# Two buffers for both experts' down weights, and the triangular solve split between two engines

### What is the reference?

```python
# branch B, per head and chunk: (I + m) is unit lower triangular
m = jnp.where(strict, einsum('nbhik,nbhjk->nbhij', kb, kc) * decay, 0.0)
sol = lax.linalg.triangular_solve(m + jnp.eye(C), rhs, left_side=True, lower=True, unit_diagonal=True)
...
x = x + (g_a * o_a + g_b * o_b + g_c * o_c) @ p['w_o']
# 32 experts in 4 groups, two per token, 1024 -> 512 -> 1024
gate = einsum('td,edf->tef', t, w_exp_gate[gi])
up   = einsum('td,edf->tef', t, w_exp_up[gi])
act  = silu(gate) * up * combine[:, gi, :, None]
y    = y + einsum('tef,efd->td', act, w_exp_down[gi])
...
y = rmsnorm(x + y, norm_final)
```

### What was edited?

- Columns 15 to 30 of the solve run on VectorE, in the same gaps, ahead of that engine's other work there; the transposed copy follows the last column on VectorE. The clearing of the merge buffers moves one gap earlier.
- The plain inverse has its own semaphore from the transposed one. The first `m_load` is issued right behind the store of the plain inverse; for the first chunk the lower factor `t_lo` is loaded first, the upper one after the transposed store.
- The down weights have two buffers for each expert of a pair. The second set lies over `x1` and `x_res` (regions M and CQ), the small buffers of the passes move elsewhere. Pair 1's down weights are requested once `x1` has been transposed; later ones two pairs ahead of their buffer's reuse. The last pair's down weights wait for no down product of pair 14.
- `yt` is five separate tiles in other places; the read-back waits for `oh_mm` (a product behind the last gate products) instead of `quarter_mm` (the first quarter of the last down products).

```diff
-    gap(0, ("conv_s", 1), ("solve", 15, 18))
-    gap(1, ("sd_u",), ("solve", 18, 22))
-    gap(2, ("zero",), ("solve", 22, 26), ("turn_v", 0))
-    gap(3, ("solve", 26, 31), ("inv_turn",))
+    gap(0, ("solve", 15, 18), ("conv_s", 1))
+    gap(1, ("zero",), ("solve", 18, 22), ("sd_u",))
+    gap(2, ("solve", 22, 26), ("turn_v", 0))
+    gap(3, ("solve", 26, 31))
...
-        yt = place("yt", [TT, NT, 2, D], "RA", 2 * D)
+        y_out = place("y_out", [128, KD, T], "RAW", D)
+        yt = [place(f"yt{t}", [TT, 2, D], *(("ZG", 0) if t == 0 else ("RA", 8 * T + 2 * D * (t - 1)))) for t in range(NT)]
...
-        e_down = [place("e_down0", [128, DE // 128, D], "ZG"), place("e_down1", [128, DE // 128, D], "RAW", 8192)]
+        e_down = [[place(f"e_down{side}{i}", [128, DE // 128, D], *at_) for i, at_ in enumerate(homes)] for side, homes in
+                  enumerate(((("ZG", 0), ("RAW", 8192)), (("M", 0), ("CQ", 0))))]
...
+        def column_product(tt, j):
+            n, m = 31 - j, j + 1
+            return tt(inv_s[:, 0:n * m].rearrange("p (n m) -> p n m", n=n),
+                      a32[:, j, j + 1:32].rearrange("p (n o) -> p n o", o=1).to_broadcast([128, n, m]),
+                      inv[:, j, 0:m].rearrange("p (o m) -> p o m", o=1).to_broadcast([128, n, m]), ALU.mult)
+
+        def column_out(tt, j):
+            n, m = 31 - j, j + 1
+            below = inv[:, j + 1:32, 0:m]
+            return tt(below, below, inv_s[:, 0:n * m].rearrange("p (n m) -> p n m", n=n), ALU.subtract)
...
+            def load_pair(e, used, side):
+
+                load_gate_up(e, used)
                 sp.wait_ge(y_mm, 2 * used)
-                sp.dma_start(e_down[0][:], pair("w_down", e, 1)[:, 0]).then_inc(ed_loaded[0], 16)
-                sp.dma_start(e_down[1][:], pair("w_down", e + 1, 1)[:, 0]).then_inc(ed_loaded[1], 16)
+                load_down(e + 2, side)
...
-                sp.dma_start(e_down[1][:], pair("w_down", 1, 1)[:, 0]).then_inc(ed_loaded[1], 16)
+                sp.dma_start(e_down[0][1][:], pair("w_down", 1, 1)[:, 0]).then_inc(ed_loaded[0], 16)
+                sp.wait_ge(xp_turned, NPART)
+                load_down(2, 1)
...
             def load_last(used):
...
-                sp.wait_ge(y_mm, 2 * used)
                 for f in range(DE // 128):
...
             def load_second():
...
-                nf = DE // 256
-                sp.wait_ge(half_mm, 2)
-                for i in range(2):
-                    sp.dma_start(e_down[i][:, 0:nf], pair("w_down", 2 + i, 1)[:, 0, 0:nf]).then_inc(ed_loaded[i], 16)
                 sp.wait_ge(y_mm, 2)
-                for i in range(2):
-                    sp.dma_start(e_down[i][:, nf:2 * nf], pair("w_down", 2 + i, 1)[:, 0, nf:2 * nf]).then_inc(ed_rest, 16)
+                load_down(4, 0)
...
             def load_inverse(c):
-                sp.wait_ge(t_zero, 2 * c + 1)
-                for i, dst in ((1, t_up[c % 2]), (0, t_lo)):
-                    if i == 0:
+                sp.wait_ge(t_zero, 2 * c + (1 if c else 2))
+                for i, dst in ((1, t_up[c % 2]), (0, t_lo)) if c else ((0, t_lo), (1, t_up[0])):
+                    if c and i == 0:
                         sp.wait_ge(t_zero, 2 * c + 2)
+                    if not c and i == 1:
+                        sp.wait_ge(turn_stored, turn_from + 16)
...
                     sp.wait_ge(inv_done, SOLVED)
                     sp.dma_start(inv_rows[0], inv[:]).then_inc(inv_stored, 16)
+                    load_chunk_rows(0)
                     sp.wait_ge(inv_done, SOLVED + 1)
-                    sp.dma_start(inv_rows[1], inv_t[:]).then_inc(inv_stored, 16)
+                    sp.dma_start(inv_rows[1], inv_t[:]).then_inc(turn_stored, 16)
...
             sp.wait_ge(y_free, rounds * NPAIR + 1)
-            sp.wait_ge(quarter_mm, rounds)
+            sp.wait_ge(oh_mm, rounds)
...
 # VectorE
-                elif e == "inv_turn":
-                    dve.wait_ge(inv_done, SOLVED)
-                    copy(inv_t[:], inv[:].rearrange("p i k -> p k i")).then_inc(inv_done, 1)
+                elif e == "solve" and ev[1] >= SOLVE_SPLIT:
+                    for j in range(ev[1], ev[2]):
+                        dve.wait_ge(inv_done, 2 * j)
+                        column_product(tt, j).then_inc(inv_done, 1)
+                        dve.wait_ge(inv_done, 2 * j + 1)
+                        column_out(tt, j).then_inc(inv_done, 1)
+                    if ev[2] == 31:
+                        dve.wait_ge(inv_done, SOLVED)
+                        copy(inv_t[:], inv[:].rearrange("p i k -> p k i")).then_inc(inv_done, 1)
```

More of the change, by code:

```diff
@@ L281 @@
 EU_EXTRA = 32
-SOLVED = 62
+SOLVED, SOLVE_SPLIT = 62, 15
 TOK_UNIT = (0, 1, 3, 0, 1)
@@ L479, in build_step @@
         fill = moe_buf("fill", [128, 16])
[L480 to L498, removed]
+        sel = moe_buf("sel", [TT, NT, 2, CAP], BF16)
+        slot_w = [moe_buf(f"slot_w{i}", [128, 1]) for i in range(2)]
+        slot_r = [moe_buf(f"slot_r{i}", [128, 1]) for i in range(2)]
+        slot_v = moe_buf("slot_v", [128, 9])
+        slot_n = moe_buf("slot_n", [128, 4])
+        rows_of = [moe_buf(f"rows_of{i}", [128, 1], I32) for i in range(2)]
+        pair_v = moe_buf("pair_v", [TT, NT, 2, 9], BF16)
+        oh_t = moe_buf("oh_t", [128, T])
+        xt = place("xt", [128, KD, 128], "RA", 2 * D)
+        sg = place("sg", [128, DE], "RA", 3 * D)
+        act_r = place("act_r", [128, DE], "RA", 3 * D + DE)
+        act_t = place("act_t", [128, DE // 128, 128], "HT", 3 * NT * D // 2)
         y_rows = nc.dram_tensor("y_rows", (2 * T, D), F32).ap()
@@ L545, in build_step @@
         t_zero, t_loaded = sem("t_zero"), sem("t_loaded")
+        up_loaded, up_from = mem_loaded, 16
+        turn_stored, turn_from = ws_loaded, 32
         m_loaded = [sem(f"m_loaded{i}") for i in range(2)]
@@ L564, in build_step @@
         eg_loaded, eu_loaded = sem("eg_loaded"), sem("eu_loaded")
-        ed_loaded = [sem(f"ed_loaded{i}") for i in range(2)]
+        ed_loaded = [sem(f"ed_loaded{side}") for side in range(2)]
         sel_ready, rows_mm, rows_ready = sem("sel_ready"), sem("rows_mm"), sem("rows_ready")
@@ L575, in build_step @@
         eu_rest, eu_rest_in = raw_loaded[2], 16 * len(range(2, NBLK, 3))
-        quarter_mm = sem("quarter_mm")
-        eg_rest, ed_rest = raw_loaded[0], raw_loaded[1]
-        eg_rest_in, ed_rest_in = (16 * len(range(i, NBLK, 3)) for i in range(2))
+        eg_rest, eg_rest_in = raw_loaded[0], 16 * len(range(0, NBLK, 3))
         yt_loaded = [sem(f"yt_loaded{i}") for i in range(NT)]
@@ L649, in pair, with load_down, load_gate_up @@
                 return a[w][bass.ds(e, n)].rearrange("o p (k n) -> p o k n", o=n, n=DE if w != "w_down" else D)
-            def load_pair(e, used):
+            def load_down(e, side):
+                for i in range(2):
+                    sp.dma_start(e_down[side][i][:], pair("w_down", e + i, 1)[:, 0]).then_inc(ed_loaded[side], 16)
+            def load_gate_up(e, used):
                 sp.wait_ge(gate_mm, used)
@@ L680, in load_last @@
                 sp.dma_start(e_up[:, :, kh:KD], pair("w_up", NE - 2, 2)[:, :, kh:KD]).then_inc(eu_rest, 16)
-                sp.wait_ge(y_mm, 2 * used)
                 for f in range(DE // 128):
                     for i in range(2):
-                        sp.dma_start(e_down[i][:, f], pair("w_down", NE - 2 + i, 1)[:, 0, f])\
-                            .then_inc(quarter_loaded[f] if f < DE // 128 - 1 else ed_loaded[i], 16)
+                        sp.dma_start(e_down[1][i][:, f], pair("w_down", NE - 2 + i, 1)[:, 0, f])\
+                            .then_inc(quarter_loaded[f] if f < DE // 128 - 1 else ed_loaded[1], 16)
             def load_second():
@@ L711, in load_inverse, with load_chunk_rows @@
                         own = slice(32 * b + NH * c, 32 * b + NH * c + NH)
-                        sp.dma_start(dst[blk, :, blk], inv_rows[i, own].rearrange("h i k -> i h k")).then_inc(t_loaded, 16)
+                        sp.dma_start(dst[blk, :, blk], inv_rows[i, own].rearrange("h i k -> i h k"))\
+                            .then_inc(up_loaded if i else t_loaded, 16)
+            def load_chunk_rows(c):
+                sp.dma_start(m_t[c % 2][:], m_rows[NH * c:NH * c + NH].rearrange("h j i -> j h i"))\
+                    .then_inc(m_loaded[c % 2], 16)
             xk = a["x_t"].rearrange("p (k n) -> p k n", k=KD)
@@ L794, in _ @@
                     sp.dma_start(inv_rows[0], inv[:]).then_inc(inv_stored, 16)
+                    load_chunk_rows(0)
                     sp.wait_ge(inv_done, SOLVED + 1)
-                    sp.dma_start(inv_rows[1], inv_t[:]).then_inc(inv_stored, 16)
+                    sp.dma_start(inv_rows[1], inv_t[:]).then_inc(turn_stored, 16)
                 elif e == "t_load":
                     if ev[1] == 0:
-                        sp.wait_ge(inv_stored, 32)
+                        sp.wait_ge(inv_stored, 16)
                     load_inverse(ev[1])
```

(70 more changed lines are left out.)

1 line of the change is left out of this document (removed).

### Where does the old version spend its time?

The page is one execution under the profiler, slowest core; times in us unless marked ns, Lnnn a source line. Parts: engine busy times, 40 slices in busy tenths (PEclk is TensorE's granted clock), DMA queues, the critical chain, the costliest instruction groups (busy, mean ns, idle before and its releaser), DMA issues.

```text
span 1357.0 us, 23622 instructions
## 1 busy us (share of the span) xinstructions
PE 1266.0 (93%) x10186; PEld 986.7 (73%) x10186; DVE 480.5 (35%) x798; ACT 424.2 (31%) x730; POOL 217.6 (16%) x295
## 2 busy tenths in 40 slices
PE   5999999999999999959999897999999999999996
PEld 4999997888999998859999796544445444444543
DVE  5441353433346656423344776211111111111113
ACT  5532225433243567513456552001001010110004
POOL 0450000000122212830111054010000001000003
PEclk9999999999999999979999997999999999999997
DMA  5234339441262134332113249799999999999987
GB/s 225 94 109 151 117 130 367 157 181 68 89 220 74 63 102 123 114 101 86 55 40 111 105 165 376 315 398 424 430 430 432 431 431 430 430 430 430 431 333 173
DMA packets 68521, 317.91 MB, mean 234 GB/s; under 512 B 30143, under 2 KB 38719, under 8 KB 45521
## 3 DMA queue, kind: packets, MB, share of 16 engines
q1 hardware_dynamic: 66137, 312.80, 59.1%
q0 software_dynamic: 2304, 3.94, 0.8%
HBM read 296.07 MB, written 25.10 MB: 237 GB/s over the span
## 4 chain that ended last, share of the span: by engine, by line
PE 64%; DMA 20%; DVE 5%; ACT 5%; POOL 2%; issue 2%; SPq 1%; POOLq 0%; ACTq 0%; DVEq 0%
PE pp L957 31%; DMA e_up<-in_w_up 17%; PE pp L1134 14%; PE pp L1123 3%; PE pp L1007 2%; DMA yt<-y_rows 1%; PE pp L1333 1%; DVE w_l L2108 1%; PE pp L1353 1%; PE pp L927 1%; POOL inv_s L1968 1%; POOL inv L1973 1%; PE pp L1361 1%; ACT w_h L1537 1%; DMA raw<-in_w_blk 1%
## 5 line engine op out<-in xcount | busy, mean ns | idle before, releaser
L957 PE MATMUL pp<-ht_h,w_h 128*128 128x260 f32 x1248 | 262.1, 291 | 0.6 <-DVE w_l L2108 0.6
L957 PE MATMUL pp<-ht_h,w_l 128*128 128x260 f32 x1248 | 252.3, 284 | 0.0
L957 PE MATMUL pp<-ht_l,w_h 128*128 128x260 f32 x1248 | 252.1, 284 | 0.0
L957 PEld LDWEIGHTS pp<-ht_h,w_h 128*128 128x128 f32 x1248 | 193.4, 190 | 5.0 <-issue 3.6
L957 PEld LDWEIGHTS pp<-ht_l,w_h 128*128 128x128 f32 x1248 | 193.4, 190 | 0.0
L957 PEld LDWEIGHTS pp<-ht_h,w_l 128*128 128x128 f32 x1248 | 193.4, 190 | 0.0
L2108 DVE TENSOR_TENSOR w_l<-raw,w_h 128x2048 fp32r<-128x2048 f32 x52 | 122.3, 2351 | 100.9 <-ACT w_h L1537 100.9
L1134 PE MATMUL pp<-e_up,xt 128*64 128x512 f32 x512 | 114.9, 602 | 16.7 <-DMA e_up<-in_w_up 16.7
L1123 PE MATMUL pp<-sel,h2p 104*128 104x128 bf16 x1920 | 114.7, 222 | 2.6 <-DVE sel L2560 2.6
L1537 ACT ACTIVATE w_h<-raw 128x2048 fp32r<-128x2048 f32 x52 | 99.6, 1916 | 47.4 <-PE pp L957 43.4
L1134 PE MATMUL pp<-e_gate,xt 128*64 128x512 f32 x512 | 112.6, 592 | 1.4 <-DVE xt L2607 1.4
(11 more groups left out here) (443 smaller groups left out, 1699.3 us busy)
## 6 DMA issues: line engine op xcount, KB each, us to landing
e_gate<-in_w_gate SPq DMA_DIRECT2D x15, 4096.0 KB, 20.8
e_down<-in_w_down SPq DMA_DIRECT2D x28, 2048.0 KB, 14.3
e_up<-in_w_up SPq DMA_DIRECT2D x14, 4096.0 KB, 22.6
raw<-in_w_blk SPq DMA_DIRECT2D x52, 1024.0 KB, 5.2
kv_ring<-in_cache_k SPq DMA_DIRECT2D x8, 1024.0 KB, 6.6
kv_ring<-in_cache_v SPq DMA_DIRECT2D x8, 1024.0 KB, 4.8
s_ring<-in_state_gdn SPq DMA_DIRECT2D x16, 512.0 KB, 5.0
e_up<-in_w_up SPq DMA_DIRECT2D x3, 2048.0 KB, 17.8
```

The costliest lines, as they stand in the source:

```text
L957: last = mm(dst, w_[:, k, cs], x_[:, k, ts], start=(k == 0 and q == 0), stop=(k == KD - 1 and q == 2))
```

### How fast was the old version?

| | |
|---|---|
| median of 3 runs | 1358.15 us (1356.75 to 1359.48) |
| profiled execution | 1358.79 us, span 1357.0 us |
| busy: PE, DVE, ACT, POOL | 93%, 35%, 31%, 16% |
| share of the chain that ended last | PE 64%, DMA 20%, DVE 5%, ACT 5%, POOL 2% |
| wait in that chain for `e_up` weights | 17% |
| wait of TensorE behind VectorE's in-order queue (L1415), 560 to 720 us | 11.7 us, once |
| last pair's down products on TensorE (L1134) | 1317.18 to 1324.27 us |
| ScalarE per result tile (L1870 to L1873) | 1.06 + 0.19 + 0.29 + 0.20 + 1.15 us |

### What did the forecast say?

It took TensorE to stand behind the column solve, weight transfers (about 430 GB/s) to bound the experts, and the last down product and ScalarE's tiles the tail: 1358 - 8 + 1 - 6 = 1345 us, range 1338 to 1352.

### Faster or slower?

The kernel now needs 1.5% less time.

The changed kernel takes 1337.93 us (1337.39 to 1338.72, 4 runs) against 1358.49 us of the kernel before (1356.75 to 1359.48, 4 runs): ratio 0.9851, 95% interval 0.9833 to 0.9868. The profiled execution has a span of 1335.9 us, 21.1 us shorter than before (1357.0).

What follows compares the result with a forecast made beforehand.

Steps and rivals of the forecast that it cites:

- The main cause, the inverse: Column solve before the first merge product: columns 15 to 30 on VectorE bring that product from 599.44 to about 591.5, minus 8 us.
- The last column: End of the column solve: 11 us of work plus about 6 us of other VectorE work, done near 582.5 instead of 587.4.
- The experts: Expert stage, bound by weight transfers: early load of pair 1's down weights delays later up weights by about 1 us, plus 1.
- the hole of the weight stream: Around 855 us, before the first pair: room for 3.6 MB of the early down load's 4.2 MB, 0.6 MB missing.
- The tail: Read-back of the result rows at the end: it can go 9 us earlier, about 6 survive, minus 6 us.
- ScalarE's pace per tile: End of the kernel: 2.9 us per tile, five tiles, bounds the tail together with TensorE's last down product.
- The way to a slower kernel that was named: VectorE's in-order solve holds back weight splits and decay products, early down load delays up weights 9.8 us: about 1363 us; slower 0.04.
- the other half of that fear: Around the inverse: VectorE's in-order solve holds back the weight splits TensorE waits for; no separate size given.

### Why was the prediction right in direction and short in size?

**The main cause, the inverse: forecast -8, measured -15.1 just behind the merge product, -15.0 at the first gather of the experts.** The prediction said that TensorE stands behind the column solve, and that columns 15 to 30 on VectorE with an earlier load of the lower factor bring the first merge product from 599.4 to about 591.5 us. The stage and the mechanism were right, the size of this term was the step that failed. It has three parts, and they add up to the 15.06 us by which a tile soon after the merge is earlier (610.64 to 595.58):

- The last column ends at 579.87 instead of 587.36, 7.5 us earlier; 4.9 were forecast (582.5). The 32 operations, 0.43 us down to 0.19 each, took 11.8 us with the gaps between them, where 11 were estimated; but the other work of VectorE between them took 2.7 us where 6 were estimated (565.33 to 579.87 is 14.5 us, 11.8 + 2.7). Part of this is not VectorE's speed: before, GpSimd cleared three merge buffers between the columns, 2.7 us from 575.74 us on in which the solve stood still; now it clears them beside VectorE's columns. No run separates that share.
- From the last column to the merge product it takes 7.35 us (579.87 to 587.22) instead of 12.08 (587.36 to 599.44), 4.7 less; 3.1 were forecast. In this trace the merge product does not wait for the inverse any more: the chain that sets it runs over ScalarE's and VectorE's work on the decay products, where TensorE waits 0.3 us. The inverse is close behind, for with one down buffer and the same solve TensorE waited 0.9 us for it.
- 2.8 us were not in the forecast: TensorE ran at half clock behind its wait. Before, its granted clock was 0.50 of full (1.2 of 2.4 GHz) from 590 to 595 us and from 600 to 605, after it had stood nearly idle from 580 to 590 (0.28 us busy); the merge product and the 24 matmuls behind it took 3.65 + 4.04 us. In the changed kernel the clock is 1.00 from 580 us on, and they take 1.94 + 2.91. The trace before had shown this, and the sum left it out. Busy time by stage of the kernel before (behind the length TensorE's busy us; third from the end the granted clock):

```profile
580.00:590.00 10.00, 0.28 (x3) 0.07 (x1) 2.62 (x2) 0.71 (x3) 7.06 (x17) 0.75 0.14 59
...
600.00:605.00 5.00, 5.00 (x25) 5.00 (x25) 0.85 (x2) 0.00 (x0) 0.00 (x0) 0.50 0.58 231
```

The same stage of the changed kernel:

```profile
580.00:590.00 10.00, 9.53 (x81) 8.70 (x80) 5.76 (x9) 7.95 (x21) 0.00 (x0) 1.00 0.71 192
```

With the solve alone put back on GpSimd the kernel took 1346.4 us, 8.5 more than the changed one (10.7 at the last up load of the profiled execution); with the old order of stores and loads alone 1344.4 us, 6.5 more (7.1 at the last up load). Moving the transposed copy out of VectorE's way with the solve still on GpSimd wins nothing (1352.5 us): TensorE's 11.7 us wait behind VectorE becomes a 14.0 us wait at the merge product, which starts at 595.8 instead of 595.5 us. So it is the time at which the inverse is there that was bought, not only a free queue.

**The experts: forecast +1, measured +1.5.** The prediction said that the early load of the second pair's down weights fits for the most part into the hole of the weight stream ahead of the first pair (3 GB/s from 855 to 860 us before), and wins nothing by itself. Counted from the first gather, the last up load lands 1.2 us sooner with one buffer than with two, and 4.7 us later with two buffers but without the early load. The deeper buffer puts one more 4 MB load ahead of the up weights, and the hole pays for most of it. Only the 4.7 is clear of the scatter: in the five traces with the experts as changed this stretch takes 432.9 to 434.1 us, against 432.4 before. That TensorE starts to wait for up weights one pair earlier than before (912.55 us, or 927.6 on the clock of the kernel before, against 955.43) fits this.

**The tail: forecast -6, measured -7.6.** The prediction said that the read-back can go 9 us earlier and that ScalarE's pace per tile leaves 6 of them. The read-back did go 10 us earlier against the last products, and ScalarE's chain does set the end: from 1315.28 us on it runs without a gap, some 2.8 us per tile. The mechanism was right and the forecast 1.6 us short, no more than traces scatter (71.0 to 72.8 us from the last up load to the end with this same tail). With the read-back held until the first quarter of the last down products the whole gain goes (78.7 us from the last up load to the end, as before; 71.1 in the changed kernel). With the earlier read-back but one down buffer 4.4 us of it come, for the last down load is then in the way: the first result tile arrives 17 us behind the issue instead of 7.6. So the prediction was incomplete in giving the second buffer no part in the tail: there, not in the stream, it is worth 3.2 us.

**The sum.** -15.0 + 1.5 - 7.6 = -21.1 us of span; forecast -13. The time came out 0.07 us under the stated range. The way to a slower kernel that was named, VectorE's in-order solve holding back what TensorE waits for, occurred in small and was covered. Columns 15 to 17 now stand ahead of VectorE's convolution of the sample tokens, which starts at 567.96 instead of 562.77 us; ScalarE's outputs behind it come later, TensorE stands 3.3 us for them until 571.51 us, and its mean granted clock from 570 to 580 us is 0.66 instead of 1.00. With the solve on GpSimd and all else as changed, this wait is not there. The first decay products start at 580.26 instead of 574.37 us, and it is this later chain that now sets the merge product. The weight split behind the solve, the other half of that fear, starts earlier, at 580.90 instead of 588.93 us. What the convolution ahead of the columns would win no run shows.

The Trainium skill has the order rule behind the blocked queue: PSUM — Partial Sum Buffer, Engine vs sequencer instructions, states that the queues of ScalarE, VectorE and GpSimd are strictly first in, first out. The traces agree: in the kernel before, a copy that waited for GpSimd held VectorE's work for 18.55 us.

```profile
587.38 1.63 DVE L2370 COPY inv_t<-inv 128x1024 f32<-128x1024 f32 x1 [18.55 <-POOL inv L1973]
```

With that copy moved behind the weight split, the split ran at 574.43 instead of 588.93 us.

### What carries over to other kernels?

When a long chain of small dependent operations sits on one engine, look for what stands behind its result on other engines' in-order queues, and then at the path to its use: freeing the queue alone moved the wait, shortening the chain removed it. Ask, too, what the moved work now stands in front of on its new engine. Count what TensorE's idle time costs afterwards too, as the rows of the matmuls behind a wait show their slower clock. In the stage bound by transfers the second buffer gained here only where it took a load out of the way of a later one, and a hole in the stream paid for its extra load; price the issue point of the last read-back on its own.

### What did the runs show of the hardware that was not expected?

GpSimd's and VectorE's small operations were slower side by side. In the kernel before, a 252-element product on GpSimd took 2.64 us while VectorE split a weight block (2.28 us from 560.57), and the next one, of 255 elements, 0.62:

```profile
560.68 2.64 POOL L1968 TENSOR_TENSOR inv_s<-a,inv 128x252 f32<-128x252 f32 x1
...
564.24 0.62 POOL L1968 TENSOR_TENSOR inv_s<-a,inv 128x255 f32<-128x255 f32 x1
```

The other way round, five of VectorE's seven 64-element operations on the sample state took 0.66 to 0.74 us beside GpSimd's solve; in the changed kernel, where GpSimd clears buffers beside the first three and does nothing beside the rest, all seven took 0.22 to 0.28 us. The first two in the timeline of the kernel before, one quick and one slow:

```profile
564.72 0.28 DVE L2405 TENSOR_TENSOR s_u<-s_sv,s_bc 128x64 f32<-128x64 f32 x1 [0.42 <-ACT qkv L1727]
565.04 0.67 DVE L2406 TENSOR_TENSOR s_u<-qkv,s_u 128x64 f32<-128x64 f32 x1
```

One experiment moved such a meeting: with the solve on GpSimd and VectorE's next weight split let past the transposed copy, that split ran beside the solve, and the product of 231 elements that it met took 2.52 us (from 574.97) instead of 0.59, the split itself 2.61 instead of 2.27. The split solve may gain from this too, since columns 15 to 30 no longer run beside VectorE's other work; no run here separates that share. The Trainium skill, SBUF — State Buffer, Who interferes with whom, states that a VectorE instruction with two SBUF inputs contends with a GpSimd instruction that reads SBUF, not with one that only writes it. The numbers above agree.
